# The four transposes of a block's inner activations stand one by one between the first products of the next unit

### Which function is being tuned?

```python
def moe_swiglu(x, w_router, b_router, w_gate, w_up, w_down):
    ...
    logits = xt @ w_router + b_router
    top_val, top_idx = lax.top_k(logits, TOP_K)
    gates = jax.nn.softmax(top_val, axis=-1)
    combine = jnp.sum(jax.nn.one_hot(top_idx, N_EXPERTS, dtype=jnp.float32) * gates[..., None], axis=1)
    for e in range(N_EXPERTS):
        h = jax.nn.silu(xt @ w_gate[e]) * (xt @ w_up[e])
        y = y + combine[:, e:e + 1] * (h @ w_down[e])
```

### Which lines change?

`turn` is gone. Its waits are in `may_turn`, and each of its four transposes is issued inside `mm3_turning`: one after the first and one after the second matmul of a product. For block b-1 they stand in the first two products of the first up unit, in place of ahead of it; for the last block, in the first two products (`kk == 0`) of the second down unit. The waits are taken at the head of the unit. The increment of `m_turned` stays on the last transpose.

```diff
+            def mm3_turning(o, a, b, first, last, block, c):
+                (a_hi, a_lo), (b_hi, b_lo) = a, b
+                pe.matmul(o, a_hi, b_hi, start=first, stop=False, skip_group_check=True)
+                turn_part(block, c)
+                pe.matmul(o, a_lo, b_hi, start=False, stop=False, skip_group_check=True)
+                turn_part(block, c + 1)
+                return pe.matmul(o, a_hi, b_lo, start=False, stop=last, skip_group_check=True)
+
+            def turn_part(block, c):
+                m = pe.transpose(bank(6)[:, c * P:(c + 1) * P], m_h[:, block % 2, c * P:(c + 1) * P], ident)
+                if c == 3:
+                    m.then_inc(m_turned, 1)
...
-                def first_product(j, b, g):
+                def first_product(j, b, g, turning=None):
...
+                        if turning is not None and k2 == 0:
+                            may_turn(turning)
...
+                            if turning is not None and k < 2:
+                                m = mm3_turning(o, x, w, k == 0, False, turning, 2 * k)
+                            else:
+                                m = mm3(o, x, w, k == 0, k == KC - 1)
...
-                def turn(b):
+                def may_turn(b):
                     pe.wait_ge(m_prod, blocks + (b + 1))
                     if not (first and b == 0):
                         pe.wait_ge(mT_lo_ready, blocks + b)
-                    for c in range(4):
-                        m = pe.transpose(bank(6)[:, c * P:(c + 1) * P], m_h[:, b % 2, c * P:(c + 1) * P], ident)
-                    m.then_inc(m_turned, 1)
...
-                def second_product(j, b, k2):
+                def second_product(j, b, k2, turning=None):
                     unit_ready(j)
+                    if turning is not None:
+                        may_turn(turning)
...
+                            if turning is not None and kk == 0:
+                                m = mm3_turning(bank(4 + h), x, w, b == 0 and c == 0, False, turning, 2 * h)
...
                     first_product(j, b, 0)
-                    if b >= 1:
-                        turn(b - 1)
...
-                    first_product(j + 2, b, 1)
+                    first_product(j + 2, b, 1, b - 1 if b >= 1 else None)
...
                         second_product(j, b - 1, 0)
-                        if b == E_BLOCKS - 1:
-                            turn(b)
-                        second_product(j + 1, b - 1, 1)
+                        second_product(j + 1, b - 1, 1, b if b == E_BLOCKS - 1 else None)
```

More of the change, by code:

```diff
@@ L989, in first_product @@
                             pe.wait_ge(g_lo_ready, item * 2 + (k2 + 1))
+                        if turning is not None and k2 == 0:
+                            may_turn(turning)
                         for kk in range(4):
                             k = 4 * k2 + kk
-                            m = mm3(bank(2 * (b % 2) + g), (g_hi[:, k, :], g_lo[:, k, :]),
-                                    (hi[:, kk, :], lo[:, kk, :]), k == 0, k == KC - 1)
+                            o = bank(2 * (b % 2) + g)
+                            x, w = (g_hi[:, k, :], g_lo[:, k, :]), (hi[:, kk, :], lo[:, kk, :])
+                            if turning is not None and k < 2:
+                                m = mm3_turning(o, x, w, k == 0, False, turning, 2 * k)
+                            else:
+                                m = mm3(o, x, w, k == 0, k == KC - 1)
                         m.then_inc(unit_used, 1)
-                def turn(b):
+                def may_turn(b):
                     pe.wait_ge(m_prod, blocks + (b + 1))
@@ L1011, in second_product @@
                         for h in range(2):
-                            m = mm3(bank(4 + h), (mT_hi[:, b % 2, c, :], mT_lo[:, b % 2, c, :]),
-                                    (hi[:, kk, h * 512:(h + 1) * 512], lo[:, kk, h * 512:(h + 1) * 512]),
-                                    b == 0 and c == 0, b == E_BLOCKS - 1 and c == 3)
+                            x = (mT_hi[:, b % 2, c, :], mT_lo[:, b % 2, c, :])
+                            w = (hi[:, kk, h * 512:(h + 1) * 512], lo[:, kk, h * 512:(h + 1) * 512])
+                            if turning is not None and kk == 0:
+                                m = mm3_turning(bank(4 + h), x, w, b == 0 and c == 0, False, turning, 2 * h)
+                            else:
+                                m = mm3(bank(4 + h), x, w, b == 0 and c == 0, b == E_BLOCKS - 1 and c == 3)
                     m.then_inc(unit_used, 1)
```

### Where does the old version spend its time?

One profiled execution on the slowest core, in us unless ns is written; L12 is line 12 of the kernel. 1 busy time (PEld: TensorE's weight loads), 2 busy tenths in 40 slices (PEclk: granted clock), 3 DMA queues, 4 the chain that ended last, 5 costly groups with the idle time before them and its releaser, 6 DMA issues.

```text
span 1436.8 us, 19983 instructions
## 1 busy us (share of the span) xinstructions
PE 1417.1 (99%) x7482; PEld 1206.3 (84%) x7482; DVE 1124.5 (78%) x879; ACT 946.6 (66%) x772; POOL 63.6 (4%) x87
## 2 busy tenths in 40 slices
PE   9999999999999999999999999999999999999996
PEld 7988999989888888888888888888888888888885
DVE  6465555446557899988898898898889889889997
ACT  5375444434656677777777687787777768768774
POOL 0011000000001000000000000000000000001000
PEclk9999999999999999999999999999999999999998
DMA  9832655566443899999999999999999999999992
GB/s 362 328 118 88 215 190 182 179 202 234 147 147 115 309 367 380 357 395 395 354 388 394 365 375 394 397 338 396 396 344 395 394 358 380 395 395 341 396 396 87
DMA packets 197117, 445.03 MB, mean 310 GB/s; under 512 B 7216, under 2 KB 30768, under 8 KB 196800
## 3 DMA queue, kind: packets, MB, share of 16 engines
q1 hardware_dynamic: 191856, 425.22, 80.7%
q0 software_dynamic: 4656, 18.45, 3.5%
q10 hardware_dynamic: 544, 0.52, 0.1%
HBM read 438.41 MB, written 5.77 MB: 309 GB/s over the span
## 4 chain that ended last, share of the span: by engine, by line
PE 93%; DVE 4%; ACT 2%; issue 1%; POOL 0%; DMA 0%; DVEq 0%
PE ps L642 29%; PE ps L644 29%; PE ps L643 29%; PE ps L1002 2%; DVE ps L1493 1%; DVE x_tok L1518 1%; DVE x_tok L1504 0%; PE ps L957 0%; ACT w_hi L1100 0%; PE ps L742 0%; DVE w_lo L1372 0%; PE ps L649 0%; DMA ret_qkT<-xT 0%; PE ps L730 0%; PE ps L939 0%
## 5 line engine op out<-in xcount | busy, mean ns | idle before, releaser
L1729 DVE TENSOR_TENSOR w_lo<-raw,w_hi 128x2048 fp32r<-128x2048 f32 x261 | 595.3, 2290 | 85.4 <-ACT w_hi L1272 84.9
L1272 ACT ACTIVATE w_hi<-raw 128x2048 fp32r<-128x2048 f32 x261 | 501.0, 1919 | 168.2 <-PE ps L644 168.2
L642 PE MATMUL ps<-w_hi,g_hi 128*128 128x512 f32 x672 | 266.3, 396 | 0.0
L644 PE MATMUL ps<-w_lo,g_hi 128*128 128x512 f32 x672 | 262.2, 390 | 0.0
L643 PE MATMUL ps<-w_hi,g_lo 128*128 128x512 f32 x672 | 261.8, 390 | 0.0
L1372 DVE TENSOR_TENSOR w_lo<-raw,w_hi 128x2048 fp32r<-128x2048 f32 x67 | 153.3, 2290 | 133.2 <-ACT w_hi L1100 133.2
L1100 ACT ACTIVATE w_hi<-raw 128x2048 fp32r<-128x2048 f32 x67 | 128.2, 1913 | 98.8 <-PE ps L644 91.8
L1729 DVE TENSOR_TENSOR xT_lo<-raw,xT_hi 128x2048 fp32r<-128x2048 f32 x72 | 164.7, 2288 | 12.5 <-ACT xT_hi L1272 12.4
L1272 ACT ACTIVATE xT_hi<-raw 128x2048 fp32r<-128x2048 f32 x72 | 138.1, 1918 | 46.9 <-PE ps L644 46.9
L642 PE MATMUL ps<-xT_hi,w_hi 128*128 128x256 f32 x544 | 154.8, 285 | 1.3 <-DVE xT_lo L1376 1.3
L643 PE MATMUL ps<-xT_hi,w_lo 128*128 128x256 f32 x544 | 153.9, 283 | 0.0
(11 more groups left out here) (283 smaller groups left out, 1887.1 us busy)
## 6 DMA issues: line engine op xcount, KB each, us to landing
raw<-e_gate SPq DMA_DIRECT2D x112, 1024.0 KB, 8.2
raw<-e_up SPq DMA_DIRECT2D x112, 1024.0 KB, 8.5
raw<-e_down SPq DMA_DIRECT2D x112, 1024.0 KB, 8.3
raw<-w_qkv SPq DMA_DIRECT2D x12, 1024.0 KB, 5.1
raw<-w_in SPq DMA_DIRECT2D x11, 1024.0 KB, 18.5
raw<-w_gate SPq DMA_DIRECT2D x11, 1024.0 KB, 5.2
raw<-w_up SPq DMA_DIRECT2D x11, 1024.0 KB, 5.1
raw<-w_down SPq DMA_DIRECT2D x11, 1024.0 KB, 5.0
```

The lines of the kernel that those rows point to most:

```text
L642: pe.matmul(o, a_hi, b_hi, start=first, stop=False, skip_group_check=True)
L644: return pe.matmul(o, a_hi, b_lo, start=False, stop=last, skip_group_check=True)
L1272: act.activation(moe_hi(j), raw[:, u % RAW, :], ACT.Copy).then_inc(hi_ready, 1)
L1729: dve.tensor_tensor(moe_lo(j), raw[:, u % RAW, :], moe_hi(j).bitcast(F32), ALU.subtract).then_inc(lo_ready, 1)
```

### How fast was the old version?

| what | value |
| --- | --- |
| time, median of 3 runs | 1438.52 us |
| profiled execution: time, span | 1438.61 us, 1436.8 us |
| PE (matmul) busy | 1417.1 us, 99% of the span |
| PEld (weight load) busy | 1206.3 us, 84% |
| DVE busy | 1124.5 us, 78% |
| ACT busy | 946.6 us, 66% |
| chain that ended last | PE 93%, DVE 4%, ACT 2% |
| of it lines 642, 643, 644 (`mm3`) | 29% each |
| of it line 1002 (the transposes of `m_h`) | 2% |
| transposes of `m_h` in the trace | 224, first at 488.3 us, last at 1414.2 us |
| granted TensorE clock, 480 to 1420 us | 1.00 |

### What was predicted before the run?

TensorE was taken to bound the experts' stage, busy 99% of the span. The sum was 1438.5 + 4.5 (late turns at item ends) + 1 (fp32r loads) = 1444 us, range 1437 to 1450.

### What happened to the run time?

New time over old: 1.0026, so close to no change.

| | before | after |
| --- | --- | --- |
| time, median of 9 runs each | 1438.54 us (1438.31 to 1440.17) | 1442.49 us (1442.01 to 1444.44) |
| span of the profiled execution | 1436.8 us | 1440.7 us |
| PE busy | 1417.1 us, 99% | 1420.2 us, 99% |
| PEld busy | 1206.3 us | 1200.5 us |
| DVE busy, ACT busy | 1124.5, 946.6 us | 1124.7, 947.1 us |

The ratio is 1.0026 (95% interval 1.0017 to 1.0035): 3.95 us slower, by the medians.

The account below looks back on a forecast made before the run.

Parts of the forecast that it names:

- That spreading would save nothing on TensorE: Experts' stage, TensorE: four weight loads exposed per turn before and four after, each transpose costing 0.11 us in a row.
- The four matmuls of two columns: Profile rows cited as costing 0.45 us, the same as four transposes, so weight loads are paid, not columns.
- 0 to 2 us more for these loads: Over 224 transposes (56 turns): exposed loads are fp32r in place of float32; 1 us in the sum.
- The stalls at the item ends: Last block of 8 items: turn 1.1 us later against 0.73 slack, plus wake-up; 3 to 6 us lost.
- That ordinary blocks have slack: In most blocks ACT is busy elsewhere, so a turn ending 1.1 us later has slack.
- The other side: Exposed fp32r load much shorter than 0.11 us: 9 us gained, 4.5 lost, 1434 us; faster by over 0.2%: 0.16.

### Why was the prediction right, and where its sizes were off?

The prediction was 1444 us, slower, within 1437 to 1450; measured were 1442.49 us, 3.95 us slower where 5.5 was the sum.

The main cause of the outcome is the place of an item's last turn. Its fourth transpose now comes behind five long matmuls, so ScalarE's copy `mT_hi` starts 1.17 us later, and VectorE's `mT_lo`, made from it, and the last weight unit, which ScalarE rounds behind it, come late for TensorE. With the last turn of each item alone spread, and all others in a row, the kernel lost 3.0 to 3.1 us; with that turn late but not spread it lost 2.5 to 2.7; with all others spread and that one put back, 0.6 to 0.7.

**That spreading would save nothing on TensorE: right.** The step was that what a short matmul costs is the exposed weight load behind it, four per turn either way. Four transposes cost 0.46 us spread and 0.44 in a row, and in the trace the load of the long matmul behind a transpose starts with that transpose. That it is the load, and not a least distance of 0.11 us between any two matmuls, is argued and not shown: both give these numbers. The Trainium skill (TensorE: Matmul & The Clock Gate, "LDWEIGHTS (loading the stationary operand)") puts a load at its columns divided by 1.2 ns, 107 ns for 128 columns. By that rule, four of them are an estimated 0.43 us in either order; the trace agrees, with 0.11 us per short matmul, whether it streamed 128 columns or two. The records of the loads themselves are longer, 0.14 us for a transpose's and 0.19 for a long matmul's. The four matmuls of two columns that the prediction counted are two in the kernel, each recorded twice.

**0 to 2 us more for these loads: right, at the low side.** With the 48 ordinary turns spread alone the kernel lost 0.6 to 0.7 us, about 0.014 us per turn; with every turn spread, what is not due to late item ends is about as much, 0.6 us. What of it is the load and what are slightly slower matmuls behind it was not told apart.

**The stalls at the item ends: right mechanism, but the term was sized too high. 4.5 us stood in the sum (range 3 to 6), 3.0 to 3.1 were measured, and two errors partly cancel in that.** The step took the turn's delay of 1.1 us whole, less a slack of 0.73 from the end of `mT_lo` to its product, and added wake-up time, 0.4 to 0.7 us for each of 8 items. First, the delay did not reach `mT_lo` whole. Before the change VectorE was still writing `w_lo` when `mT_hi` was done, which hid 0.5 us: `mT_hi` started 1.17 us later, `mT_lo` ended 0.67 later. A turn only 0.45 us later cost nothing in seven items of eight, as this requires. The slack of 0.73 us was therefore not used up: in the first two items `mT_lo` still ended 0.09 us before its product was due. What was lost there is the time by which a waiting matmul starts behind the end of its input, 0.16 us in the first item and 0.32 in the second, less those 0.09. So the first seven item ends cost 0.15 and then 0.31 to 0.37 us, not 0.4 to 0.7. Second, the 8 items were taken as alike. The last one lost 0.84 us, 0.72 of it where TensorE waited for `w_lo` of the last unit: ScalarE rounds that unit right behind its copy of `mT_hi`. In the other items eight transposes of tokens (0.8 us) stand ahead of that unit and cover it. (Another 0.12 us is lost at the second gate unit of the second item, whose `w_lo` came late in the same way.) The forecast had looked only at the data of the turn and not at what stood behind it in ScalarE's queue.

**That ordinary blocks have slack: right in its effect, and its reason held in most blocks.** ScalarE was said to be busy elsewhere in most of them. In the new kernel it waited for a turn 16 times and not 8: at eight of the 48 ordinary turns it idled too, about 1.0 us each. TensorE shows no late matmul there, as the product that reads the result comes later.

**The other side, 1434 us by a spread transpose at 0.07 us,** did not happen: it cost 0.115.

0.25 us behind the last expert product is left without a shown cause. It is lost where TensorE waits for VectorE's `y_lo`, for 1.55 us before the change and 1.78 us after it. That stretch moved by 0.0 to 0.15 us in three of the four experiments and by 0.4 us in the one that spread the last turns alone, so part of it may be scatter.

### What carries over to other kernels?

- Spreading short matmuls among long ones on a busy TensorE gained nothing here: 0.11 us for each, in a row or spread, with 128 columns or two. Count short matmuls, each with the weight load behind it, and not columns.
- A hand-over that goes on to another engine should end as early as it can. Before moving one, take for each reader the time from its input's end to its start, and look whether that input was itself late for another reason; a delay smaller than these costs nothing, and beyond them it costs the engine that sets the end. Keep some 0.3 us of the slack for the wait itself: a matmul whose input ended 0.09 us before it was due was late all the same.
- Follow the queue of the engine that copies: what stands behind the delayed copy is delayed as well. And look at the iteration that lacks what pads the others, often the last.

### What did the runs show of the hardware?

The same wait is not equally long everywhere. From the end of `mT_lo` to the waiting matmul's effective start were 0.16 us in the first item (584.69 to 584.85) and 0.32 us in the second (703.95 to 704.27). The item ends cost 0.15 in the first and 0.31 to 0.37 in the six items that run inside the program's loop. Whether the loop, where a wait compares with a register's value, makes the difference was not tried. It is not all of it: behind the loop, in the last item, the wait for `w_lo` took 0.23 us from its end (1423.25 to 1423.48), and the one wait for `y_lo` behind the experts, the same instruction each time, left TensorE idle for 1.55 us in the kernel before, 1.78 in the new one and 1.94 with the last turns alone spread.

The two groups of executions part within the first 11 us, as far as the six profiled ones show. Matmuls of 512 columns start 0.23 us apart there in one and 0.43 in the other, on the same code. PE's timeline of the kernel before:

```profile
7.61 0.39 PE L642 MATMUL ps<-w_hi,xT_hi 128*128 128x512 f32 x1
7.83 0.39 PE L643 MATMUL ps<-w_hi,xT_lo 128*128 128x512 f32 x1
```

And of the kernel with the row behind the second long matmul:

```profile
8.30 0.63 PE L642 MATMUL ps<-w_hi,xT_hi 128*128 128x512 f32 x1
8.72 0.63 PE L643 MATMUL ps<-w_hi,xT_lo 128*128 128x512 f32 x1
```

A pace of 0.43 is what the level of 1.2 GHz gives for 512 columns (512 / 1.2 = 427 ns), and 0.23 is near what 2.4 GHz gives (213 ns). The granted clock in 7 to 11 us was 0.59 in one of the four profiled experiments, all of the upper group, and 1.00 in the other three, though their matmuls went at 0.43 us too; so for so short a stretch the starts tell more than that column. TensorE had been busy for 0.69 us of the microsecond from 5 to 6 and for 0.1 to 0.2 us of the next in both kernels of the lower group and in three of the four of the upper, so these rows do not show what parts the groups.
